# A decoder block on one core: the final norm moved into the last item of the expert stage

## The chip, the cores and the metric

The kernel runs on one core of a Trainium2 chip. The metric is the device time of one execution in microseconds (us). The comparison is with the kernel before on the same chip. TensorE is called PE here, VectorE DVE, ScalarE ACT, GpSimd POOL and SyncE SP; SP only issues transfers.

## What is computed

A decoder block for 1024 tokens of width 1024 in fp32: a mixer (short convolution, differential attention, cross-attention into a memory), then a feed-forward stage with 32 experts of which each token takes 4, then a last RMSNorm over the rows. What matters here is the end:

```python
x = x + mix @ w_mix_out[l]
h = rmsnorm(x, ffn_norm_g[l]).reshape(B * S, D)
x = x + moe_ffn(h, router_w[l], router_b[l], w_gate_up[l], b_gate_up[l],
                w_down[l], b_down[l]).reshape(B, S, D)
return rmsnorm(x, final_norm_g)
```

A token's row of the output is its residual row plus four gated expert results, divided by its root mean square and multiplied by the final gain.

## The kernel before

The block up to the router fills the first quarter of the time. The router writes, for every expert, a list of its tokens in DRAM (`list_d`), the residual rows to `acc_d` and the normed rows to `h_d`. After that comes the expert stage, cut into *items*. An item is one expert with up to 256 of its tokens, in one or two blocks of 128 rows; a second block of at most 64 rows is called "short". How many items there are depends on the routing, so a table in SBUF (`table`, made by DVE and turned by PE) holds for each item its expert, the start of its list and its size plus one; a size of zero says that there is no such item. The data here give 35 items, 0 to 34, and the last has one block.

Each engine has its own program. All of them run the same double loop: 12 groups of 4 places (`Fori(0, MAX_ITEMS // GROUP)`, then `Fori(0, GROUP)`). Each reads sizes from the table into registers (`value_load`, lines 635 and 639 to 641 on POOL, 997 to 1002 on PE) and skips a group or a place whose size is zero. `by_size` picks one of three bodies: one block, one and a short one, two blocks.

An item works on 12 weight units of 1 MB (`UNITS`): 0 to 3 for gate and up of the first half, 4 to 7 for the second half, 8 to 11 for the down projection, which go through a ring of 12 slots in SBUF (`ring`; unit u lives in slot `home(u)`, which is 4 for unit 0). Every fp32 unit is split in two parts for the matmuls: ACT copies the high part (`high_unit`, line 1150), DVE subtracts to get the low part (`low_unit`, line 1568), and PE does four k-steps of three matmuls of 512 columns (`use_unit`, line 938), with one more for the bias at the first half of a sum. PE raises `w_used` at each unit's end, and SP refills the slot with the same unit of the next item (line 528). Between these the activations are turned (line 922), split by `a_high` (line 1198) and `a_low` (line 1589), and at the end ACT scales the result by the gate into `y_rows` (`results`, line 1211) and raises `y_made`.

The order of work within an item is written out by hand for each engine (`item`, lines 963, 1216 and 1638). On ACT the end of it is: high parts 8 and 9, the next item's first x block, high parts 10 and 11, `a_high(1)`, the next item's units 0 to 2, `results`. On DVE it is: low part 9, the next item's x block, low part 10, `a_low(1)`, low part 11, the next item's units. PE needs high and low part 10 and `a_low(1)` for unit 10.

POOL gathers the rows of the item after next (line 603), and at an item's end adds `y_rows` into `acc_d` with an indirect DMA that adds, one block after the other (line 609). If there is no second block it sends a dummy transfer (line 660), so that the semaphores count alike. Then it moves the lists on (line 666), or, after the last item, raises `all_added` (line 681).

The final stage follows. SP waits for `all_added`, and loads the eight tiles of 128 residual rows (line 532) and the final gain (line 534). ACT takes the squares and the root of each tile (lines 1276, 1278), DVE the reciprocal and the scaling (lines 1694, 1695), and SP stores each tile (line 537). At the end every engine drains and meets the others at a barrier (line 89 of a helper).

Of the kernel before, what the change touches and what calls it, by code (L numbers as in the profile page):

```python
# [24 lines left out]
i32 = mybir.dt.int32  # L25
# [5 lines left out]
P = 128  # L31
D = 1024
# [35 lines left out]
SHORT = P // 2  # L68
LIST = EXPERTS * S
# [17 lines left out]
def hymba_kernel(nc, a, out):  # L87
    ctx = ExitStack()
    with ctx:
# [34 lines left out]

        def final_tile(t):

            return ring[:, t // 2, D * (t % 2):D * (t % 2) + D]
# [70 lines left out]
        def w_low_part(u):  # L198
# [50 lines left out]
        e_rstd = sb("e_rstd", [P, NT])  # L249
        h2T = wk[:, 5, :].rearrange("p (k t) -> p k t", k=KD)  # L250
# [23 lines left out]
        table_f = sb("table_f", [64, 3])  # L274
        table = sb("table", [3, 64], i32)
# [16 lines left out]
            "gain_in", "idx_in", "idx_moved", "idx_kept", "all_added", "pick_made",  # L292
# [13 lines left out]
        s_fout = sem("final_out")  # L306
        s_gf = sem("final_gain_in")
# [93 lines left out]
        def h_bank(half, k):  # L401

            return k if half == 0 else 4 + k % 4

# [7 lines left out]
        def _(sp):  # L412
# [129 lines left out]
        def _(pool):  # L542
# [69 lines left out]

            load_list(slice(0, CAP))
# [20 lines left out]
            with pool.Fori(0, MAX_ITEMS // GROUP) as group:  # L634
                size_group = pool.value_load(table[2:3, bass.ds(group * GROUP + 1, 1)], min_val=0, max_val=CAP + 1)
                with pool.If(size_group > 0):
                    with pool.Fori(0, GROUP) as place_in:
# [4 lines left out]
                        with pool.If(size_now > 0):  # L642
# [20 lines left out]
                            with pool.If(size_next > 0):  # L663
                                pool.wait_ge(s["idx_kept"], it + 1)
                                pool.sem_inc(s["pool_waited"], 1)
                                pool.tensor_copy(idx_now[:, :, :], idx_next[:, :, :]).then_inc(s["idx_moved"], 1)
                                pool.wait_ge(s["idx_moved"], it + 2)
                                pool.sem_inc(s["pool_waited"], 1)
                                with pool.If(size_far > 0):
                                    for b in range(BLOCKS):  # L670
                                        pool.wait_ge(s_gather[b], it * 16 + 48)
                                    pool.sem_inc(s["pool_waited"], 1)
                                    pool.tensor_copy(idx_next[:, :, :], idx_far[:, :, :]).then_inc(s["idx_kept"], 1)
                                    pool.wait_ge(s["idx_kept"], it + 2)
                                    first = pool.value_load(table[1:2, bass.ds(it + 4, 1)], min_val=0,
                                                            max_val=LIST + LIST_PAD - CAP)
                                    load_list(bass.ds(first, CAP))
                                with pool.Else():
                                    pool.sem_inc(s["idx_kept"], 1)
                            with pool.Else():  # L680
                                pool.sem_inc(s["all_added"], 1)
                            pool.sem_inc(s["pool_waited"], 1)


        @block.tensor
        def _(pe):
# [222 lines left out]
            pe.transpose(ps[0:3, 4, 0:64], table_f[:, :], ident[0:64, 0:64]).then_inc(s["tab_ps"], 1)  # L909
# [99 lines left out]
        def _(act):  # L1009
# [205 lines left out]

            def item(it, size_next, kinds):
                high_unit(it, 3)
# [13 lines left out]
                with act.If(size_next > 0):  # L1231
                    x_high(0, it + 1, "full")
# [3 lines left out]
                with act.If(size_next > 0):  # L1236
# [9 lines left out]
                if "short" not in kinds:  # L1246
                    act.sem_inc(s["rest_made"], 6)

# [14 lines left out]
            with act.Fori(0, MAX_ITEMS // GROUP) as group:  # L1263
                size_group = act.value_load(table[2:3, bass.ds(group * GROUP + 1, 1)], min_val=0, max_val=CAP + 1)
                with act.If(size_group > 0):
                    with act.Fori(0, GROUP) as place_in:
# [7 lines left out]
            for t in range(NT):  # L1274
                act.wait_ge(s_final[t], 16)
                act.activation(wk[:, 4, :], final_tile(t), ACT.Square, accum_out=e_ssq[:, t:t + 1]).then_inc(s["act_chain"], 1)
                act.wait_ge(s["act_chain"], 18 + t + 1)
                act.activation(e_std[:, t:t + 1], e_ssq[:, t:t + 1], ACT.Sqrt, scale=1.0 / D, bias=eps[:, :]).then_inc(s_fsq, 1)
# [3 lines left out]
        def _(dve):  # L1282
# [255 lines left out]
            link(dve.tensor_tensor(start, end, nch, ALU.subtract))  # L1538
            link(dve.tensor_scalar(tmp, end, jj, None, ALU.is_le))
# [21 lines left out]
            dve.tensor_copy(table[:, :], ps[0:3, 4, 0:64]).then_inc(s["tab_made"], 1)  # L1561
# [75 lines left out]

            def item(it, size_next, kinds):
                low_unit(it, 3)
# [11 lines left out]
                with dve.If(size_next > 0):  # L1651
# [68 lines left out]
```

## Time and profile before

| | us |
|---|---|
| median of 3 runs | 2256.92 (2256.70 to 2257.46) |
| the profiled execution | 2256.25 |
| its span, first to last instruction | 2254.6 |
| PE busy | 2141.4 (95%) |
| DVE busy | 1560.6 (69%) |
| ACT busy | 1334.9 (59%) |
| POOL busy | 349.7 (16%) |
| mean granted clock of PE | 0.980 |

Durations and points of time below are from the profiled execution, in us from the start of its span. The page of the profile gives sums over the whole span; for a change at the end of the program the chain of waits and the order of time in the last 75 us are the views to read. Lines such as L637 are lines of the kernel; an engine's name with a q behind it is its sequencer (register work, branches, waits).

### The profile page before, as it was taken

The page shows a single profiled execution, that of the slowest core. Times are in us where ns is not written, and L with a number is a line of the kernel's source. Part 1 is how long each engine was busy: PE and PEld are TensorE (multiplying, and loading weights), DVE is VectorE, ACT ScalarE, POOL GpSimd, SP SyncE. Part 2 cuts the span into 40 slices and gives each one's busy share as a digit, 9 for nine tenths or more (in the row PEclk, how much of TensorE's full clock was granted, in tenths as well). Part 3 has the DMA queues.
Part 4 walks back from the last instruction along what each step waited for, and adds up shares of the span by engine and source line. Part 5 has one row for each costly group of instructions (what it writes and reads, how often), then busy time and mean ns, then how long its engine had stood idle before and what let it go on. Part 6 is the DMA issues. An engine that isn't in the chain of part 4 may idle for free.

```text
span 2254.6 us, 34494 instructions
## 1 busy us (share of the span) xinstructions
PE 2141.4 (95%) x10722; PEld 1778.9 (79%) x10723; DVE 1560.6 (69%) x1652; ACT 1334.9 (59%) x1528; POOL 349.7 (16%) x306
## 2 busy tenths in 40 slices
PE   7999999895999999999999999999999999999993
PEld 6889767895778888878887878788888878888882
DVE  4411289666587577788669898977676888677764
ACT  5111179444465467677567777775556777566554
POOL 1000000023121012022112121221220122122100
PEclk9999999997899999999999999999999999999997
DMA  5111300434797689799879999996767999677854
GB/s 200 57 56 38 112 1 1 178 106 131 263 302 239 209 285 352 248 369 366 277 233 380 369 366 361 369 332 228 235 216 237 363 370 332 227 229 238 302 164 170
DMA packets 265149, 536.23 MB, mean 238 GB/s; under 512 B 14478, under 2 KB 31144, under 8 KB 265004
## 3 DMA queue, kind: packets, MB, share of 16 engines
q1 hardware_dynamic: 248332, 488.26, 61.3%
q0 software_dynamic: 16768, 47.31, 8.7%
q8 instruction: 32, 0.52, 0.1%
q14 instruction: 17, 0.14, 0.0%
HBM read 499.03 MB, written 36.49 MB: 238 GB/s over the span
## 4 chain that ended last, share of the span: by engine, by line
PE 83%; issue 6%; DVE 5%; ACT 3%; DMA 1%; POOL 0%; DVEq 0%; ACTq 0%; SPq 0%; POOLq 0%
PE ps L688 79%; PE ps L915 1%; ACT hT_hi L1150 1%; PE ps L922 1%; DVE hT_lo L1579 1%; DVE w_lo L1568 1%; PE ps L825 1%; ACT region_mem L1185 0%; DVE work L1619 0%; DVE hT_lo L1589 0%; PE ps L697 0%; ACT hT_lo L1198 0%; DVE weight_ring L1695 0%; DVE m_max L1355 0%; DVE work L1393 0%
## 5 line engine op out<-in xcount | busy, mean ns | idle before, releaser
L688 PE MATMUL ps<-hT_hi,hT_lo 128*128 128x512 f32 (+1 forms) x4256 | 1382.5, 388 | 13.4 <-DVE hT_lo L1589 12.5
L688 PEld LDWEIGHTS ps<-hT_hi,hT_lo 128*128 128x128 f32 x4256 | 796.3, 188 | 179.8 <-DVE w_lo L1568 18.4
L1150 ACT ACTIVATE hT_hi<-weight_ring 128x2048 fp32r<-128x2048 f32 x417 | 786.7, 1915 | 161.0 <-PE ps L688 104.7
L1568 DVE TENSOR_TENSOR slots_between<-weight_ring,hT_hi 128x2048 fp32r<-128x2048 f32 x245 | 552.1, 2285 | 117.5 <-ACT hT_hi L1150 116.9
L688 PE MATMUL ps<-slots_between,hT_lo 128*128 128x512 f32 x1344 | 524.6, 390 | 0.0
L1568 DVE TENSOR_TENSOR w_lo<-weight_ring,hT_hi 128x2048 fp32r<-128x2048 f32 x140 | 319.6, 2283 | 33.9 <-ACT hT_hi L1150 33.9
L688 PE MATMUL ps<-w_lo,hT_lo 128*128 128x512 f32 (+1 forms) x896 | 336.0, 375 | 0.0
L688 PEld LDWEIGHTS ps<-slots_between,hT_lo 128*128 128x128 f32 x1344 | 252.8, 188 | 53.6
L609 POOL DMA_INDIRECT residual_rows<-work,idx_now x48 | 121.9, 2540 | 472.0 <-ACT work L1211 245.6
L688 PEld LDWEIGHTS ps<-w_lo,hT_lo 128*128 128x128 f32 x896 | 168.8, 188 | 30.3
L603 POOL DMA_INDIRECT work<-normed_rows,idx_far x49 | 87.4, 1784 | 422.0 <-PE ps L915 246.3
L688 PE MATMUL ps<-mem_there,picked 128*128 128x512 f32 x288 | 123.2, 428 | 8.7 <-issue 5.8
L1589 DVE TENSOR_TENSOR hT_lo<-ps,hT_lo 128x512 fp32r<-128x512 f32 x96 | 58.3, 629 | 93.1 <-ACT hT_lo L1198 93.1
L1185 ACT ACTIVATE region_mem<-ps,limits 128x512 f32<-128x512 f32 x76 | 51.4, 685 | 113.6 <-PE ps L688 113.0
L1596 DVE TENSOR_TENSOR work<-ps,work 64x512 f32<-64x512 f32 x60 | 40.9, 681 | 111.9 <-ACT work L1169 60.0
L589 POOL DMA_INDIRECT expert_lists<-pay,dest_i x32 | 32.7, 1021 | 496.6 <-DVE dest_i L1494 489.3
L688 PE MATMUL ps<-hT_hi,w_hi 128*128 128x512 f32 x256 | 100.9, 394 | 6.3 <-DVE hT_lo L1309 6.3
L688 PE MATMUL ps<-hT_lo,w_hi 128*128 128x512 f32 x256 | 100.2, 391 | 0.0
L688 PE MATMUL ps<-hT_hi,w_lo 128*128 128x512 f32 x256 | 100.2, 391 | 0.0
L1334 DVE COPY weight_ring<-ps 128x512 f32<-128x512 f32 x18 | 12.4, 691 | 124.5 <-PE ps L688 124.4
L688 PE MATMUL ps<-last_slot,hT_lo 128*128 128x512 f32 (+1 forms) x256 | 87.2, 364 | 0.0
L1160 ACT ACTIVATE hT_lo<-ps 128x512 fp32r<-128x512 f32 (+1 forms) x96 | 48.1, 553 | 64.1 <-PE ps L915 64.1
(254 smaller groups left out, 2430.3 us busy)
## 6 DMA issues: line engine op xcount, KB each, us to landing
weight_ring<-in_w_gate_up SPq DMA_DIRECT2D x280, 1024.0 KB, 7.9
weight_ring<-in_w_down SPq DMA_DIRECT2D x140, 1024.0 KB, 5.4
weight_ring<-in_w_mix_in SPq DMA_DIRECT2D x10, 1024.0 KB, 11.0
weight_ring<-in_x SPq DMA_DIRECT2D x8, 512.0 KB, 9.5
weight_ring<-in_w_mix_out SPq DMA_DIRECT2D x4, 1024.0 KB, 5.1
work<-in_x SPq DMA_DIRECT2D x8, 512.0 KB
residual_rows<-work SPq DMA_DIRECT2D x8, 512.0 KB
normed_rows<-work SPq DMA_DIRECT2D x8, 512.0 KB
```

What stands on the lines that cost most here:

```text
L589: pool.indirect_dma_start(list_d[:, :], bass.IndirectOffsetOnAxis(ap=dest_i[:, i, c:c + 1], axis=0), pay[:, i, c, :], None).then_inc(s["li ...
L603: pool.indirect_dma_start(xg[rows, b, :], None, h_d[:, :], bass.IndirectOffsetOnAxis(ap=idx_far.bitcast(i32)[rows, b, 0:1], axis=0)).then_ ...
L609: pool.indirect_dma_start(acc_d[:, :], bass.IndirectOffsetOnAxis(ap=idx_now.bitcast(i32)[rows, b, 0:1], axis=0), y_rows[rows, b, :], None, ...
L688: return pe.matmul(o, l, r, start=first, stop=last)
L825: last = pe.transpose(ps[:, 4 + b // 4, P * (b % 4):P * (b % 4) + P], wk[:, 2 * (n % 2), P * b:P * b + P], ident[:, :])
L915: last = pe.transpose(ps[:, bank + half, P * k:P * k + P], xg[:, b, HALF * half + P * k:HALF * half + P * k + P], ident[:, :])
L1150: act.activation(w_high_part(u), ring[:, home(u), :], ACT.Copy).then_inc(s["w_high_made"], 1)
L1160: ins = act.activation(x_split[:, 4 * half:4 * half + 4, b, 0, cols], ps[:, bank + half, :].rearrange("p (k t) -> p k t", t=P)[:, :, cols] ...
L1185: ins = act.activation(sig_b[rows, b, :], gate_b[rows, b, :] if kind == "short" else ps[:, out_bank("g", c, b, kinds), :], ACT.Relu, scale ...
L1568: dve.tensor_tensor(w_low_part(u), ring[:, home(u), :], w_high_part(u).bitcast(f32), ALU.subtract)\
L1589: ins = dve.tensor_tensor(low_place(a_split[:, ks, b], kind), ps[:, turn_bank(c, b), :].rearrange("p (k t) -> p k t", t=P)[:, :, cols], a_ ...
L1596: dve.tensor_tensor(place, ps[0:SHORT, bank, :], place, ALU.add).then_inc(s["sum_made"], 1)
```

## The change

The loops of all engines now go on only while there is a *next* item, so they hold items 0 to 33. The last item has code of its own behind the loop, on each engine. A fourth row of the table holds its number, which each engine reads after the loop (`last_item`).

Within the last item nothing is prepared for a next one. In its place the final stage is done for the rows as they are without the last item:

- POOL raises `earlier_added` when it has left the loop, then gathers the last item's own rows of `acc_d` into `xg`.
- SP waits for that, then loads the eight residual tiles into the slots of units 0 to 3, each behind the `w_used` of its unit, and behind them the gain into the slot of unit 4.
- ACT does the squares of tiles 0 to 3 and one root for them before its high parts 10 and 11, and those of tiles 4 to 7 after `a_high(1)`. Both wait for the gain, whose slot's other half takes the unused output of the squares.
- DVE scales tiles 0 to 3 before low part 10, and tiles 4 to 7 after its share of the results.
- When y is there, DVE adds the gathered rows, ACT takes their squares and root, DVE scales them with the gain, and POOL scatters them over the output, after all eight stores have landed. The result of the last item is no longer added into `acc_d`.

The core of the diff:

```diff
         def final_tile(t):
-            return ring[:, t // 2, D * (t % 2):D * (t % 2) + D]
+            return ring[:, home(t // 2), D * (t % 2):D * (t % 2) + D]
+        def final_gain():
+            return ring[:, home(FINAL_GAIN_UNIT), 0:D]
+        def final_junk():
+            return ring[:, home(FINAL_GAIN_UNIT), D:2 * D]
...
+        def last_item(eng):
+            return eng.value_load(table[3:4, 0:1], min_val=0, max_val=MAX_ITEMS - 1)
...
-            sp.wait_ge(s["all_added"], 1)
+            k = last_item(sp)
+            sp.wait_ge(s["earlier_added"], 1)
             for t in range(NT):
+                sp.wait_ge(s["w_used"], k * 12 + (HI_SLOTS + t // 2 + 1))
                 sp.dma_start(final_tile(t), acc_d[P * t:P * t + P, :]).then_inc(s_final[t], 16)
-                if t == 0:
-                    sp.dma_start(wk[:, 5, :], a["final_norm_g"].partition_broadcast(P)).then_inc(s_gf, 16)
+            sp.wait_ge(s["w_used"], k * 12 + (HI_SLOTS + FINAL_GAIN_UNIT + 1))
+            sp.dma_start(final_gain(), a["final_norm_g"].partition_broadcast(P)).then_inc(s_gf, 16)
...
+            it = last_item(pool)
+            size_now = pool.value_load(table[2:3, bass.ds(it + 1, 1)], min_val=0, max_val=CAP + 1)
+            pool.sem_inc(s["earlier_added"], 1)
+            for b in range(BLOCKS):
+                pool.wait_ge(s_xturned[b], it + 1)
+            pool.sem_inc(s["pool_waited"], 1)
+            rows_gather(0)
+            by_second(pool, size_now, lambda kind: rows_gather(1, kind),
+                      lambda: pool.dma_start(nothing[0:1, 0, :], ident[0:1, 0:16]).then_inc(s_rows_in[1], 16))
+            pool.wait_ge(s["rows_made"], 1)
+            pool.wait_ge(s_fout, 16 * NT)
+            pool.sem_inc(s["pool_waited"], 1)
+            rows_scatter(0)
+            by_second(pool, size_now, lambda kind: rows_scatter(1, kind),
+                      lambda: pool.dma_start(nothing[0:1, 1, :], ident[0:1, 0:16]).then_inc(s_rows_out[1], 16))
+            for b in range(BLOCKS):
+                pool.wait_ge(s_rows_out[b], 16)
...
+            def final_squares(n, tiles):
+                act.wait_ge(s_gf, 16)
+                for t in tiles:
+                    act.wait_ge(s_final[t], 16)
+                    act.wait_ge(s["act_chain"], 18 + t)
+                    act.activation(final_junk(), final_tile(t), ACT.Square, accum_out=e_ssq[:, t:t + 1]).then_inc(s["act_chain"], 1)
+                act.wait_ge(s["act_chain"], 18 + tiles[-1] + 1)
+                cols = slice(tiles[0], tiles[-1] + 1)
+                act.activation(e_std[:, cols], e_ssq[:, cols], ACT.Sqrt, scale=1.0 / D, bias=eps[:, :]).then_inc(s_fsq, 1)
...
             def item(it, size_next, kinds):
...
                 up_rest(it, 1, kinds)
-                with act.If(size_next > 0):
+                if last:
+                    final_squares(0, FINAL_EARLY)
+                else:
                     x_high(0, it + 1, "full")
                 high_unit(it, 10)
                 high_unit(it, 11)
                 a_high(it, 1, kinds)
-                with act.If(size_next > 0):
+                if last:
+                    final_squares(1, FINAL_LATE)
+                else:
                     high_unit(it + 1, 0)
...
-                        with act.If(size_now > 0):
+                        with act.If(size_next > 0):
...
+            def final_norms(n, tiles):
+                dve.wait_ge(s_fsq, n + 1)
+                cols = slice(tiles[0], tiles[-1] + 1)
+                dve.reciprocal(e_rstd[:, cols], e_std[:, cols]).then_inc(s["final_rstd"], 1)
+                dve.wait_ge(s["final_rstd"], n + 1)
+                for t in tiles:
+                    dve.scalar_tensor_tensor(out=final_tile(t), in0=final_tile(t), scalar=e_rstd[:, t:t + 1], in1=final_gain(),
+                                             op0=ALU.mult, op1=ALU.mult).then_inc(s_fdone, 1)
...
+            def rows_finished(it, kinds):
+                dve.wait_ge(s["y_made"], it * 2 + 3)
...
                 low_unit(it, 9)
-                with dve.If(size_next > 0):
+                if last:
+                    dve.sem_inc(s_xlow[0], 1)
+                    final_norms(0, FINAL_EARLY)
+                else:
                     x_low(0, it + 1, "full")
-                with dve.Else():
-                    dve.sem_inc(s_xlow[0], 1)
                 low_unit(it, 10)
                 a_low(it, 1, kinds)
```

PE's loop and item are changed in the same way: the loop runs while there is a next item, and the last item follows it without the turns of a next item's rows.

## Rows read from the trace of the kernel before

**Rows 1.** The page: busy time of each engine.
```profile
PE 2141.4 (95%) x10722; PEld 1778.9 (79%) x10723; DVE 1560.6 (69%) x1652; ACT 1334.9 (59%) x1528; POOL 349.7 (16%) x306
```

**Rows 2.** Chain of waits, 2219 to 2230: start, us, what.
```profile
2219.36 0.70 ACT work L1211
...
2220.84 6.15 DMA residual_rows<-work,idx_now
...
2227.78 1.56 DMA nothing<-ident
```

**Rows 3.** Windows: stretch, busy us (instructions) per engine, PEclk, DMA share, GB/s.
```profile
2238.00:2240.00 2.00, 0.00 (x0) 0.00 (x0) 1.66 (x4) 1.97 (x5) 0.00 (x0) 0.50 1.03 420
```

**Rows 4.** POOL by source line: count, ns min/median/max, first and last start.
```profile
L666 POOL COPY idx_now<-idx_next x34: 177/184/2018, 653.3 to 2200.6; 128x4 f32<-128x4 f32 x34
...
L643 POOLq COMPARE_BRANCH  x35: 34/34/50, 589.0 to 2203.6; - x35
...
L637 POOLq FUSED_REGOPS  x36: 65/65/71, 587.0 to 2230.0; - x36
L637 POOLq ALU_OP  x36: 32/32/36, 657.5 to 2232.1; - x36
...
L641 POOLq SEQ_ASSERT  x36: 18/18/18, 588.9 to 2231.9; - x36
...
L89 POOLq DRAIN  x1: 5834/5834/5834, 2235.4 to 2235.4; - x1
```

**Rows 5.** SP's loads of the final tiles by source line, and issue to landing.
```profile
L532 SPq DMA_DIRECT2D weight_ring<-residual_rows x8: 357/460/652, 2229.6 to 2233.8; - x8
...
DMA to landing us min/median/max: 3.7/8.1/10.6
```

**Rows 6.** ACT in order of time, last item and final stage.
```profile
2202.21 7.32 ACT L1150 ACTIVATE hT_hi<-weight_ring 128x2048 fp32r<-128x2048 f32 x4
2210.22 0.60 ACT L1198 ACTIVATE hT_lo<-ps 128x512 fp32r<-128x512 f32 x1 [0.68 <-PE ps L922]
...
2233.36 1.06 ACT L1276 ACTIVATE work<-weight_ring 128x1024 f32<-128x1024 f32 x1 [13.31 <-DMA weight_ring<-residual_rows]
...
2234.53 1.28 ACT L1278 ACT_TABLE_LOAD   x1
2235.82 0.30 ACT L1278 ACTIVATE e_std<-e_ssq,eps 128x1 f32<-128x1 f32 x1
```

**Rows 7.** DVE in order of time, last item and final stage.
```profile
2212.69 0.69 DVE L1589 TENSOR_TENSOR hT_lo<-ps,hT_lo 128x512 fp32r<-128x512 f32 x1
2213.29 2.29 DVE L1568 TENSOR_TENSOR w_lo<-weight_ring,hT_hi 128x2048 fp32r<-128x2048 f32 x1
...
2236.43 1.28 DVE L1695 SCALAR_TENSOR_TENSOR weight_ring<-weight_ring,e_rstd,work 128x1024 f32<-128x1024 f32 x1
```

**Rows 8.** PE's sequencer by source line, columns as in rows 4.
```profile
L1005 PEldq EVENT_SEMAPHORE  x35: 51/51/51, 634.9 to 2216.0; - x35
...
L996 PEldq COMPARE_BRANCH  x12: 76/208/215, 803.4 to 2222.9; - x12
...
L377 PEldq COMPARE_BRANCH  x23: 65/169/4197, 571.3 to 2111.3; - x23
```

**Rows 9.** PE in order of time, first item and start of the last.
```profile
572.48 0.63 PE L688 MATMUL ps<-hT_hi,hT_lo 128*128 128x512 f32 x1
572.90 0.63 PE L688 MATMUL ps<-slots_between,hT_lo 128*128 128x512 f32 x1
...
575.42 0.39 PE L688 MATMUL ps<-slots_between,hT_lo 128*128 128x512 f32 x1
575.65 0.63 PE L688 MATMUL ps<-hT_hi,hT_lo 128*128 128x512 f32 x2
...
2183.05 0.39 PE L688 MATMUL ps<-mem_there,picked 128*128 128x512 f32 x1
```

**Rows 10.** Issue to landing of POOL's gathers (line 603).
```profile
DMA to landing us min/median/max: 3.9/6.4/8.8
```

More of the change, by code:

```diff
@@ L68 @@
 SHORT = P // 2
+FINAL_GAIN_UNIT = 4
+FINAL_EARLY, FINAL_LATE = range(0, 4), range(4, S // P)
 LIST = EXPERTS * S
@@ L273, in hymba_kernel @@
         t1 = sb("t1", [64, 16])
[L274 to L275 removed]
+        table_f = sb("table_f", [64, 4])
+        table = sb("table", [4, 64], i32)
         idx_next = sb("idx_next", [P, BLOCKS, 2])
@@ L306, in hymba_kernel @@
         s_fout = sem("final_out")
+        s_rows_in = [sem(f"rows_in{b}") for b in range(BLOCKS)]
+        s_rows_out = [sem(f"rows_out{b}") for b in range(BLOCKS)]
         s_gf = sem("final_gain_in")
@@ L685, in _ @@
+            for b in range(BLOCKS):
+                pool.wait_ge(s_rows_out[b], 16)
         @block.tensor
@@ L1269, in _ @@
                         size_next = act.value_load(table[2:3, bass.ds(it + 2, 1)], min_val=0, max_val=CAP + 1)
-                        with act.If(size_now > 0):
+                        with act.If(size_next > 0):
                             by_size(act, size_now, lambda kinds: item(it, size_next, kinds))
                             act.sem_inc(s["act_item"], 1)
[L1274 to L1278, printed above, removed]
+            it = last_item(act)
+            size_now = act.value_load(table[2:3, bass.ds(it + 1, 1)], min_val=0, max_val=CAP + 1)
+            by_size(act, size_now, lambda kinds: item(it, None, kinds))
         @block.vector
@@ L1538, in _ @@
             link(dve.tensor_tensor(start, end, nch, ALU.subtract))
+            link(dve.tensor_scalar(table_f[:, 3:4], end[:, EXPERTS - 1:EXPERTS], -1.0, None, ALU.add))
             link(dve.tensor_scalar(tmp, end, jj, None, ALU.is_le))
@@ L1636, in results @@
                     dve.tensor_scalar(place, place, idx_now[0:SHORT, b, 1:2], None, ALU.mult).then_inc(s["y_made"], 1)
+            def final_norms(n, tiles):
[8 more added lines that the diff above has]
+                dve.wait_ge(s["y_made"], it * 2 + 3)
+                for b, kind in enumerate(kinds):
+                    rows = rows_of(kind)
+                    dve.wait_ge(s_rows_in[b], 16)
+                    dve.tensor_tensor(xg[rows, b, :], y_rows[rows, b, :], xg[rows, b, :], ALU.add).then_inc(s["rows_summed"], 1)
+                for b, kind in enumerate(kinds):
+                    rows = rows_of(kind)
+                    dve.wait_ge(s["rows_std"], b + 1)
+                    dve.wait_ge(s["rows_summed"], b + 1)
+                    dve.reciprocal(rows_rstd[rows, b:b + 1], rows_std[rows, b:b + 1]).then_inc(s["rows_rstd"], 1)
+                    dve.wait_ge(s["rows_rstd"], b + 1)
+                    ins = dve.scalar_tensor_tensor(out=y_rows[rows, b, :], in0=xg[rows, b, :], scalar=rows_rstd[rows, b:b + 1],
+                                                   in1=final_gain()[rows, :], op0=ALU.mult, op1=ALU.mult)
+                ins.then_inc(s["rows_made"], 1)
             def item(it, size_next, kinds):
+                last = size_next is None
                 low_unit(it, 3)
@@ L1657, in item @@
                 low_unit(it, 11)
-                with dve.If(size_next > 0):
+                if not last:
                     low_unit(it + 1, 0)
@@ L1666, in item @@
                     dve.sem_inc(s["sum_made"], 6)
+                if last:
+                    final_norms(1, FINAL_LATE)
+                    rows_finished(it, kinds)
                 dve.sem_inc(s["dve_item"], 1)
@@ L1686, in _ @@
                         size_next = dve.value_load(table[2:3, bass.ds(it + 2, 1)], min_val=0, max_val=CAP + 1)
-                        with dve.If(size_now > 0):
+                        with dve.If(size_next > 0):
                             by_size(dve, size_now, lambda kinds: item(it, size_next, kinds))
                             dve.sem_inc(s["dve_item"], 1)
-            dve.wait_ge(s_gf, 16)
-            for t in range(NT):
-                dve.wait_ge(s_fsq, t + 1)
-                link(dve.reciprocal(e_rstd[:, t:t + 1], e_std[:, t:t + 1]))
-                dve.scalar_tensor_tensor(out=final_tile(t), in0=final_tile(t), scalar=e_rstd[:, t:t + 1], in1=wk[:, 5, :],
-                                         op0=ALU.mult, op1=ALU.mult).then_inc(s_fdone, 1)
+            it = last_item(dve)
+            size_now = dve.value_load(table[2:3, bass.ds(it + 1, 1)], min_val=0, max_val=CAP + 1)
+            by_size(dve, size_now, lambda kinds: item(it, None, kinds))
 _INS = ["x", "mem", "rel_bias", "attn_norm_g", "w_mix_in", "conv_w", "lambda_qk", "diff_subln_g", "mem_norm_g",
```

70 lines of the change are left out of this document (46 added, 24 removed).

## The prediction

> **What bounds the kernel now.** PE is busy for 95% of the span [rows 1], but it has nothing in the last stretch, and the change is about that stretch. So I read the end first. In the chain of waits [rows 2] ACT writes the last half of y at 2219.36, its scatter-add into the residual rows takes 6.15 us, a dummy transfer that stands in for the missing second block 1.56 us, and only then, 0.3 us after 2229.34, SP issues the loads of the final stage. From there to 2254.6 the DMA engines are the limit: a stretch of 2 us out of it has a DMA share above 1 at about 420 GB/s [rows 3], so a 512 KB tile takes 1.25 us, and 17 of them pass (8 tiles and the gain in, 8 tiles out). The tail behind PE is thus 35 us: 10 us of adding, 25 us of final stage. The change tries to place those 25 us beside the last item (35 items run: each but the last copies a list [rows 4], x34). What decides is when the loads may start, and what stands behind them in each engine's queue.
>
> **Step 1, when the loads start.** They now wait for "earlier_added", which POOL gives after it has left the loop. POOL reads the sizes of place 34 (the last item) and comes to that place's branch at 2203.6 [rows 4]. Before, it went in; now it is sent past. Then it walks a second empty place, three empty groups, and two register reads. The walk of before gives the prices [rows 4]: an empty place is 2230.0 to 2232.1 and its own branch and loop step, 2.3 us; from the last assertion of the empty place (2231.9) to the drain behind the loop (2235.4), three groups, 3.5 us; the three register reads of a place 1.9 us (2230.0 to 2231.9), so 0.65 us each. So 2203.5 + 2.3 + 3.5 + 2 x 0.65 = 2210.6. SP issues at 2210.8. The slots of units 0 to 4 are free by then (below), so their waits cost nothing.
>
> **Step 2, when the gain lands.** SP now issues eight tiles first and the gain ninth. Before, nine loads of the same size went out in a row, the last at 2233.8, and the longest landing is 10.6 us [rows 5]: the ninth is there 14.8 us after the first issue. That gives 2225.6. The new gather of the last item's rows (512 KB, POOL's queue) runs beside them: nothing if it takes idle moments, 1.3 us if it takes a full tile's turn; I take 0.4, since the first loads left the engines part idle: 2226.0. The Trainium skill ("DMA: Bandwidth & Descriptors", "Issuing engines are not separate DMA queues") says that transfers of all issuers interleave on the same 16 engines; by that rule the whole 1.3 us would be paid, and the share above 1 in [rows 3] agrees with it. The sum would be 0.9 us later.
>
> **Step 3, ACT in the last item.** This is the added wait that matters. final_squares(0) waits for the gain (its scratch is the other half of the gain's slot), and it stands in ACT's order before high parts 10 and 11 and a_high(1), which PE needs for the last two units. Without it ACT would go on after unit 9's high part. Now it waits until 2226.0. A square, its accumulator read, the table load and a root take 2233.36 to 2236.12 = 2.76 us [rows 6]; three more squares at 1.2 us each (2233.36 to the table load at 2234.53), 3.6. Squares ready at 2232.4. High 10, high 11 (1.83 us each by the four in 7.32 us) and a_high (0.6) follow: 2236.7.
>
> **Step 4, DVE.** final_norms(0) also stands before low part 10 and a_low(1). Four scalings at 1.2 us (1.28 each, and the next starts 0.09 before the end, as after the 0.69 at 2212.69) and 0.3 for the reciprocal [rows 7]: 2237.5. Low part 10 is 2.29, a_low 0.69: 2240.5. Low part 11: 2242.7, hidden behind unit 10.
>
> **Step 5, PE.** PE leaves the loop too. Its walk of before is 2216.0 to 2222.9 [rows 8]; with one more place (2.3) and two reads (1.5) up to 11 us pass before the last item, less what its queue still holds, so it starts between 2190 and 2194 in place of 2183.05 [rows 9]. Units 0 to 4 are 14 us of it (12 or 13 matmuls each at 0.23), used by about 2205 to 2208, before step 1 ends; unit 9 is done some 31 us after the start, by 2225 at the latest. Both losses are covered: PE waits until 2240.5 anyway, at least 15 us. If that cover were gone, 7 to 11 us would be paid. Then 24 matmuls at 0.23 = 5.5 us. The clock is a second cost: after the idle stretch of the first item matmuls ran at a pitch of 0.42 (half clock, 1.2 GHz) until about 575.4, for some 3.5 us, then at 0.23 [rows 9]. Eight of 24 at 0.2 more is 1.6 us (bounds: 0, and 4.8 if all 24 are slow). PE ends at 2247.8 with 0.2 for the last one's end.
>
> **Step 6, the last item's own rows.** y is written by 2248.5 (0.7, [rows 2]). final_norms(1) runs 2242.7 to 2247.9 on DVE, beside unit 11, and is not late. Then in series: the sum of y and the gathered rows, 128x1024 (no such row; between half of the 2.29 of a 128x2048 subtraction and the 1.28 of a scaling [rows 7]), 1.2; square and root without table load 1.5, reciprocal and scaling 1.6 by [rows 6, 7], with 0.2 for hand-overs: 2253.0. The stores of the late tiles are issued by 2248 and need some 4 us alone, so they are just in time.
>
> **Step 7, the scatter into the output.** Before, from the end of ACT's row (2220.06) to the landing (2226.99) is 6.9 us [rows 2], but that one adds. The new one only writes; a gather landed in 3.9 us at best [rows 10], 2.2 less than the 6.15. I take 6.9, the row that also writes to HBM by POOL's list: 2259.9. The dummy transfer now goes beside it.
>
> **Step 8, POOL's drain.** At the end of the program POOL needed 5.83 us for its drain, from 2235.4 [rows 4], though its last transfer had landed at 2229.34 [rows 2]. It was hidden behind SP's stores. Now POOL is the last engine, and nothing covers it. Bounds 0 and 5.8; I take 5.8, since it had nothing outstanding. With 0.5 for the branch before it and the closing semaphores the span ends at 2266.2.
>
> **Sum.** 2266.2 - 2254.6 = +11.6 us. The profiled execution took 2256.25 us, 1.65 around its span, and 0.67 under the median of 2256.92. Forecast 2256.25 + 11.6 = 2267.9. Added register work elsewhere (one DVE column, a fourth table row) is below 0.3 us, once. Inside the loop an If is gone; PE reads ahead there, so nothing is gained.
>
> **Rivals.**
> (a) The end on POOL is cheap: no exposed drain (-5.8) and a plain write at a gather's speed (-2.2). This gives a time of 2259.9. For: no row has either operation at the end of the chain. Against: the drain's row had no open work. 0.18.
> (b) The overlap works, faster than before. If the gain were there when ACT comes to it, PE would end about 36.3 us after 2190.5, at 2226.8; then 0.7 + 1.2 + 1.6 + 1.6 + 6.9 + 6.3 with small hand-overs gives 2245.2, a time of 2247. Every us of the gain's landing before 2226 moves the end by one; break-even with 2254.6 is a landing at 2214.4, thus a first load near 2199.7. POOL copies the list behind item 33's last add at 2200.6 [rows 4], so it can't. It needs (a) as well. 0.07.
> (c) New code is fetched cold. One branch of PE at the first item, past a body not yet run, took 4.197 us against a median of 0.169 [rows 8]. If POOL's way out of the loop costs the same, all of step 2 onwards moves: 2272. POOL's code behind the loop is short and straight, so 0.10. The Trainium skill ("Runtime: NRT & Kernel Launch", "Instruction fetch mechanics") says that fetch ahead is sequential and a taken branch out of the window waits for its page. By that rule POOL, which falls out of its loop, pays nothing, and the 4.2 us of PE agree.
>
> **How the numbers follow.** Forecast 0.62, (a) 0.18, (b) 0.07, (c) 0.10, other slower ends 0.03. About 0.2% (4.5 us) is what can be told from no change. (a) lies within it in most of its chance: same 0.15. (b), with 0.01 for a price of mine that is far too high: faster 0.08. The rest is slower: 0.77. The range goes from the low end of (a), with no slow clock, 2258, to (c) with 1.3 for the gather and a slower clock, 2275.
>
> **What would show it.** Step 1: the first final load is issued near 2210.8. Step 2: ACT's first final square starts near 2226, the gain being the last to land. Steps 3 to 5: an idle stretch of PE of 15 to 20 us between units 9 and 10, ended by DVE, with the granted clock at 0.5 when it resumes. Step 5: a gap of 7 us on PE before the last item. Step 8: a POOL drain of 5.8 us just before the end. It is wrong if ACT's high parts 10 and 11 come before 2220, if the loads start before 2205, or if the drain is short.

## The result, and the profile after

The changed kernel takes 2266.9 us (median of 6 runs, 2265.48 to 2268.76) against 2256.81 for the kernel before on the same chip (6 runs, 2255.33 to 2259.13). The ratio is 1.0041, 95% interval 1.0031 to 1.0051: slower by 10.1 us. The forecast was 2267.9. The profiled execution took 2268.76 us, with a span of 2267.1.

One thing told ahead of the prediction has to be put right first. The sentence there that PE's loop and item are changed in the same way is wrong. PE's program is the old one but for one table row more to transpose: PE still runs all 35 items in its loop, with the last among them. SP's loop is the old one too: it fetches weights for a next item and so asked for one before; behind it stand the new waits and loads. Only POOL, ACT and DVE now leave the loop ahead of the last item. What that does to step 5 stands further down.

The page of the changed kernel, busy time of each engine. Against [rows 1] PE has 6 us more, 4.8 of them in the last item, with the same 206 matmuls and more of them at the lower clock. POOL has 8 us more, 7.6 of them before the last item; the cause of these is open.

```profile
PE 2147.5 (95%) x10722; PEld 1782.4 (79%) x10723; DVE 1562.3 (69%) x1650; ACT 1333.4 (59%) x1525; POOL 357.7 (16%) x308
```

The loads of the final stage, SP in order of time (start, us, what, count); in [rows 5] they began at 2229.6:

```profile
2212.33 3.94 SPq L555 DMA_DIRECT2D weight_ring<-residual_rows  x8
2216.39 0.49 SPq L557 DMA_DIRECT2D weight_ring<-in_final_norm_g  x1
2236.03 13.92 SPq L560 DMA_DIRECT2D out_rows<-weight_ring  x8
```

They begin 17 us earlier, as the change says. ACT in order of time shows what that buys. After the arrow in brackets stands what ended the idle time before the instruction:

```profile
2196.20 5.51 ACT L1200 ACTIVATE hT_hi<-weight_ring 128x2048 fp32r<-128x2048 f32 x3 [8.61 <-issue]
...
2227.99 1.06 ACT L1271 ACTIVATE weight_ring<-weight_ring 128x1024 f32<-128x1024 f32 x1 [11.55 <-DMA weight_ring<-in_final_norm_g]
...
2232.87 1.28 ACT L1274 ACT_TABLE_LOAD   x1
2234.17 0.30 ACT L1274 ACTIVATE e_std<-e_ssq,eps 128x4 f32<-128x4 f32 x1
2234.37 3.69 ACT L1200 ACTIVATE hT_hi<-weight_ring 128x2048 fp32r<-128x2048 f32 x2
2237.97 0.57 ACT L1248 ACTIVATE hT_lo<-ps 128x512 fp32r<-128x512 f32 x1
```

ACT stands 11.55 us before its first final square, waiting for the gain, the ninth of nine loads. Its high parts 10 and 11, which PE needs, come only at 2234.37, behind squares, table load and root. The first line is the other new thing: 8.61 us without a releaser, in which ACT walks the rest of its loop and enters the code behind it. DVE goes the same way, 13.41 us until the root and then four scalings before low part 10:

```profile
2234.50 0.18 DVE L1719 RECIPROCAL e_rstd<-e_std 128x4 f32<-128x4 f32 x1 [13.41 <-ACT e_std L1274]
2234.72 4.87 DVE L1722 SCALAR_TENSOR_TENSOR weight_ring<-weight_ring,e_rstd 128x1024 f32<-128x1024 f32 x4
2239.51 2.28 DVE L1646 TENSOR_TENSOR w_lo<-weight_ring,hT_hi 128x2048 fp32r<-128x2048 f32 x1
2241.71 0.68 DVE L1667 TENSOR_TENSOR hT_lo<-ps,hT_lo 128x512 fp32r<-128x512 f32 x1
```

And PE, which answers to [rows 9]: no gap where the last item begins (2186.12), one of 5.56 us before its unit 3, one of 18.11 us before unit 10, and matmuls of unit 10 at the slow pitch:

```profile
2186.12 0.39 PE L738 MATMUL ps<-mem_there,picked 128*128 128x512 f32 x1
...
2200.49 0.80 PE L738 MATMUL ps<-hT_hi,hT_lo 128*128 128x512 f32 x1 [5.56 <-DVE slots_between L1646]
...
2242.54 0.77 PE L738 MATMUL ps<-hT_hi,hT_lo 128*128 128x512 f32 x1 [18.11 <-DVE hT_lo L1667]
2243.10 0.63 PE L738 MATMUL ps<-w_lo,hT_lo 128*128 128x512 f32 x1
...
2248.22 0.43 PE L738 MATMUL ps<-w_lo,hT_lo 128*128 128x512 f32 x1
```

The windows of that stretch (columns as in [rows 3]). Unit 9 has ended at 2224.4. In the windows from 2224 to 2227 the granted clock is still 1.00, in the one from 2227 to 2228 it is 0.90, and from there until 2248.3 it is 0.50, 1.2 of 2.4 GHz; then it is 1.00 again.

```profile
2227.80:2248.30 20.50, 5.76 (x14) 4.54 (x15) 13.73 (x12) 15.17 (x23) 0.00 (x0) 0.50 0.33 131
2248.30:2251.00 2.70, 2.62 (x12) 1.83 (x10) 1.29 (x2) 0.60 (x2) 0.00 (x0) 1.00 1.02 410
```

The chain of waits of the changed kernel puts it in one view, from the gain's load on (start, us, what): one load of 11.58 us, squares, scalings, 24 matmuls, then the item's own rows in series, the scatter and a dummy transfer.

```profile
2216.39 11.58 DMA weight_ring<-in_final_norm_g
2227.99 1.16 ACT weight_ring L1271 x2
...
2235.92 2.70 DVE weight_ring L1722 x3
...
2242.54 8.40 PE ps L738 x24
2250.96 0.70 ACT work L1261
2251.68 1.24 DVE work L1730
2253.00 1.16 ACT weight_ring L1281 x2
...
2254.71 1.30 DVE work L1737
...
2256.97 1.02 POOL out_rows L644
2257.99 0.55 POOL nothing L730
```

Last, POOL's closing line, by source line (count, ns, first and last start), which answers to the drain in [rows 4]:

```profile
L92 POOLq DRAIN  x1: 5993/5993/5993, 2260.9 to 2260.9; - x1
```

The two profiled spans differ by 12.5 us, the medians by 10.1. Of the 12.5, 3.1 arose before the last item: ACT's first work for it (`picked`) starts at 2172.44 in the profile of before and at 2175.52 in that of after. In the profiles of five variants below, in which nothing ahead of it differs from the changed kernel, the same point lies between 2172.48 and 2177.49, so it wanders by some 5 us between executions. From that point to the end of the span it is 82.2 us before and 91.6 after, +9.4, close to the 10.1 between the medians. I use this "tail" below where two profiles are compared.

### The profile page after: what moved, and what is told of

Read it like the earlier page. It is cut to its first block, busy times and chain, and to the rows that moved or that the text cites. A ratio compares the mean times of both kernels' runs of the same rounds, so it can differ in the third digit from the quotient of the medians.

```text
span 2267.1 us, 34284 instructions
## 1 busy us (share of the span) xinstructions
PE 2147.5 (95%) x10722; PEld 1782.4 (79%) x10723; DVE 1562.3 (69%) x1650; ACT 1333.4 (59%) x1525; POOL 357.7 (16%) x308
## 4 chain that ended last, share of the span: by engine, by line
PE 82%; issue 7%; DVE 5%; ACT 3%; DMA 1%; POOL 0%; ACTq 0%; SPq 0%; DVEq 0%; POOLq 0%
PE ps L738 78%; ACT hT_hi L1200 1%; PE ps L965 1%; PE ps L972 1%; DVE hT_lo L1657 1%; DVE w_lo L1646 1%; PE ps L875 1%; DMA weight_ring<-in_final_norm_g 1%; DVE hT_lo L1667 0%; ACT region_mem L1235 0%; DVE work L1697 0%; DMA weight_ring<-in_w_mix_in 0%; ACT hT_lo L1248 0%; DVE m_max L1432 0%; DVE work L1470 0%
## 5 line engine op out<-in xcount | busy, mean ns | idle before, releaser
L738 PEld LDWEIGHTS ps<-hT_hi,hT_lo 128*128 128x128 f32 x4256 | 799.6, 189 | 205.5 <-DVE w_lo L1646 36.8
```

The lines of the kernel that those rows point to most:

```text
L738: return pe.matmul(o, l, r, start=first, stop=last)
```

## The experiments

Theory: the loads could start 17 us earlier, but early final work was put into ACT's and DVE's order ahead of parts that PE needs, behind the slowest load, so PE stood 18 us; and POOL, now last, exposes a drain of 6 us. Rivals: the matmuls would have been late anyway (start-up, clock); the drain waits for transfers; the walk out of the loop is what costs. Four runs undo one cost each and one joins them; the others ask why the last item has code of its own behind the loop. Each variant is told as an edit of the changed kernel. The first four were timed together, with the kernel before at 2258.36 us.

**The gain first.** SP's two lines for the gain go ahead of the loop over the tiles.

```
             sp.wait_ge(s["earlier_added"], 1)
+            sp.wait_ge(s["w_used"], k * 12 + (HI_SLOTS + FINAL_GAIN_UNIT + 1))
+            sp.dma_start(final_gain(), a["final_norm_g"].partition_broadcast(P)).then_inc(s_gf, 16)
...
-            sp.wait_ge(s["w_used"], k * 12 + (HI_SLOTS + FINAL_GAIN_UNIT + 1))
-            sp.dma_start(final_gain(), a["final_norm_g"].partition_broadcast(P)).then_inc(s_gf, 16)
```

> Edit: SP loads the gain ahead of the eight tiles instead of behind them; nothing else. Theory (ACT's wait for the ninth landing holds back high parts 10 and 11 and with them PE): the gain and tiles 0 to 3 are there some 10 us after the first issue instead of 15.6, ACT's squares of tiles 0 to 3 end near 2224 instead of 2232.9, PE's idle stretch before unit 10 falls from 18.1 to about 10 us, and the end moves by the same 8 to 9 us: a time of about 2258.3. Rival (the end is set by the 17 transfers of 512 KB, whatever their order): unchanged, 2267.

Measured: 2258.51 us, ratio to the kernel before 1.0001 (0.9991 to 1.001). That is 9.9 us less than the changed kernel, each taken against the kernel before as it ran beside it (+10.1 and +0.2). The lines of this variant, ACT and PE in order of time:

```profile
2217.70 1.06 ACT L1271 ACTIVATE weight_ring<-weight_ring 128x1024 f32<-128x1024 f32 x1 [0.57 <-issue]
2219.55 1.06 ACT L1271 ACTIVATE weight_ring<-weight_ring 128x1024 f32<-128x1024 f32 x1 [0.70 <-DMA weight_ring<-residual_rows]
...
2233.65 0.77 PE L738 MATMUL ps<-hT_hi,hT_lo 128*128 128x512 f32 x1 [8.55 <-DVE hT_lo L1667]
```

The wait for the gain is gone and PE's gap halves, from 18.11 to 8.55; what is left of it is the early squares and scalings themselves. The place of one load in a queue was worth the whole loss. With the gain out of the way ACT waits for the tiles instead (0.70 us in the second line).

**The early final work behind what PE needs.** In ACT the squares of tiles 0 to 3 go behind a_high(1), in DVE their scalings go behind the last low part. The loads stay in the order of the change.

```
 ACT:
-                if last:
-                    final_squares(0, FINAL_EARLY)
-                else:
+                if not last:
                     x_high(0, it + 1, "full")
                 high_unit(it, 10)
                 high_unit(it, 11)
                 a_high(it, 1, kinds)
                 if last:
+                    final_squares(0, FINAL_EARLY)
                     final_squares(1, FINAL_LATE)
 DVE: final_norms(0, FINAL_EARLY) in the same way, to ahead of final_norms(1, FINAL_LATE)
```

> Edit: ACT does all eight squares behind a_high(1), DVE all eight scalings behind its share of the results; loads as in the changed kernel. Theory: PE has no idle stretch between units 9 and 10 (below 2 us) and ends near 2231 instead of 2250.9, but the squares still start when the gain lands (near 2228), now with results and the last rows behind them: end 6 to 7 us earlier, a time of about 2260.4. Rival (PE's idle stretch is what the change costs): all 18 us of it come back, about 2249. Rival (it costs nothing, POOL's last steps set the end alone): unchanged, 2267.

Measured: 2262.16 us, ratio 1.0012 (1.0003 to 1.0021), 6.3 us less than the change. PE and ACT of this variant (PE's second line is the start of unit 9):

```profile
2199.98 0.79 PE L738 MATMUL ps<-hT_hi,hT_lo 128*128 128x512 f32 x1 [5.54 <-DVE slots_between L1645]
2221.59 0.50 PE L738 MATMUL ps<-mem_there,picked 128*128 128x512 f32 x1 [0.42 <-DVE w_lo L1645]
```
```profile
2227.44 1.06 ACT L1271 ACTIVATE weight_ring<-weight_ring 128x1024 f32<-128x1024 f32 x1 [5.65 <-DMA weight_ring<-in_final_norm_g]
```

PE has no gap before unit 10 any more: the 37 matmuls of units 9 to 11 follow each other at 0.23 us from 2221.59 to 2230.28. So the whole 18.11 us came from the work that stood ahead of PE's parts; how long that work took hung on the gain, as the variant before this one shows. But all 18 don't come back: the squares still can't start before the gain at 2227.44, and they now stand ahead of the item's results on ACT. Two thirds of what PE regained was paid again behind it.

**The signal earlier.** POOL signals "earlier_added" in the place of the last item, before it walks out of the loop.

```
                                 pool.sem_inc(s["idx_kept"], 1)
+                                pool.sem_inc(s["earlier_added"], 1)
                             pool.sem_inc(s["pool_waited"], 1)
...
-            pool.sem_inc(s["earlier_added"], 1)
```

> Edit: POOL raises the signal for the loads inside the loop, in the branch that is taken when no item after next exists, right behind the last add, instead of behind the loop. Theory (POOL's way out of the loop, about 9 us of register work, delays the loads, the gain and so PE): first load near 2203 instead of 2212.3, gain near 2219, time about 2257.7, as in the run with the gain first but by another cause. Rival (loads started earlier only wait for slots or share the engines with the last adds): gain after 2225 and 2265 or more.

Measured: 2257.12 us, ratio 0.9989 (0.998 to 0.9998), 11.3 us less than the change. SP and ACT of this variant; ACT no longer stands before its first square:

```profile
2205.13 3.99 SPq L555 DMA_DIRECT2D weight_ring<-residual_rows  x8
2210.90 0.34 SPq L557 DMA_DIRECT2D weight_ring<-in_final_norm_g  x1
```
```profile
2219.28 1.06 ACT L1271 ACTIVATE weight_ring<-weight_ring 128x1024 f32<-128x1024 f32 x1
```

The first load goes out at 2205.13 in an execution whose `picked` was at 2177.49: 27.6 us behind it, where the change needed 36.8. So POOL's walk cost 9.2 us of start. The gain landed at 2219.26. Between SP's two lines lie 1.8 us in which SP waited for the gain's slot, so the gain itself could not have gone out earlier than this. That slot is freed by PE's unit 4, which comes behind the gap before unit 3 (5.54 us here): once the loads start this early, ACT's walk holds back the gain, which it does not in the changed kernel.

**The drain.** SP waits for the last scatter, and POOL ends behind its issue.

```
-            for b in range(BLOCKS):
-                pool.wait_ge(s_rows_out[b], 16)
...
             sp.wait_ge(s_fout, 16 * NT)
+            for b in range(BLOCKS):
+                sp.wait_ge(s_rows_out[b], 16)
```

> Edit: SP and not POOL waits for the landing of the last scatter, so POOL's drain starts when the scatter is issued. Theory (the drain is about 6 us long whatever is outstanding): it starts near 2258.6 instead of 2260.9, the end comes 2.3 us earlier, a time of about 2264.7. Rival (the drain waits for POOL's own transfers): 0, 2267, or the drain gets longer by the same 2.3 us.

Measured: 2264.39 us, ratio 1.0029 (1.002 to 1.0039), 4.1 us less than the change; in the profiles the tail went from 91.6 to 88.4. Of these 3.2 us, 2.3 lie behind the scatter's issue, which is what was expected; 0.8 lie ahead of it, where this edit changes nothing. The medians differ by 1.8 us more than the landing; no profile shows where that lies, and the executions of this variant spread from 2262.51 to 2268.52. POOL of this variant, in order of time and by source line:

```profile
2253.51 1.02 POOL L646 DMA_INDIRECT out_rows<-work,idx_now  x1 [41.38 <-DVE work L1737]
2254.51 0.57 POOL L732 DMA_DIRECT2D nothing<-ident  x1
```
```profile
L92 POOLq DRAIN  x1: 6815/6815/6815, 2254.3 to 2254.3; - x1
```

POOL's last instruction ends at 2255.08 and the drain at 2261.1, 6.0 us later. With nothing outstanding it took 5.99 in the change and 5.83 in [rows 4]. Here the scatter was under way when it began (it landed at 2256.9), and it took no longer from the last instruction. So it has a length of its own, as far as two cases can tell (the joined variant below has the second, 6.0 us as well), and running it beside the landing saves the landing.

**All four together.** The four edits above in one kernel (the kernel before took 2257.21 us beside it).

> Edit: gain first, signal inside the loop, squares and scalings behind a_high(1) and the results, SP waits for the last scatter; ACT and DVE still walk out of the loop. Theory: no idle stretch of PE before unit 10, PE ends near 2231; then ACT's eight squares and two roots (12 us) and the last rows follow in series: last scatter issued near 2243, end near 2251 where the changed kernel had 2267, a ratio of 0.997 to before. Rival (the single gains overlap, since A and C gave 9 us each of the same wait): no better than C, 0.999.

Measured: 2252.33 us, ratio 0.9979 (0.997 to 0.9988): 4.9 us faster than the kernel before, the only variant clearly on that side. From its profile, DVE and POOL in order of time:

```profile
2226.03 4.87 DVE L1721 SCALAR_TENSOR_TENSOR weight_ring<-weight_ring,e_rstd 128x1024 f32<-128x1024 f32 x4
2230.91 0.18 DVE L1718 RECIPROCAL e_rstd<-e_std 128x4 f32<-128x4 f32 x1
2231.13 4.87 DVE L1721 SCALAR_TENSOR_TENSOR weight_ring<-weight_ring,e_rstd 128x1024 f32<-128x1024 f32 x4
2235.92 1.22 DVE L1729 TENSOR_TENSOR work<-work 128x1024 f32<-128x1024 f32 x1
```
```profile
2241.19 1.02 POOL L646 DMA_INDIRECT out_rows<-work,idx_now  x1 [29.37 <-DVE work L1736]
```

The start of the chain of waits of the same profile:

```profile
2193.17 1.92 ACT hT_hi L1200
...
2197.45 11.40 PE ps L738 x37
...
2219.30 1.16 ACT weight_ring L1271 x2
```

Together they save 15.0 us of the change, where the four alone add up to 31.6: three of them shorten the same wait. ACT's walk, which ends at 2193.17, now stands in the chain, and no load does. ACT's first square follows a_high without a wait, and SP even stood 6.0 us for the slot of the gain. So one of the two edits that bring the gain earlier might have been enough beside the new order; no run has it so. What is late now is DVE: PE's last matmul ends at 2227.9, ACT writes the item's results behind its squares, by 2232.1, and the sum then waits for the last of eight scalings until 2235.92. To finish the item's own rows ahead of the late scalings would be the next step; it was not tried.

**The last item inside the loop.** Why does the change put that item's code behind the loop, at the price of the walk? Here ACT and DVE hold it inside, as a second branch of each place.

```
-                size_group = act.value_load(... group * GROUP + 2 ...)
+                size_group = act.value_load(... group * GROUP + 1 ...)
...
-                        with act.If(size_next > 0):
-                            by_size(act, size_now, lambda kinds: item(it, size_next, kinds))
-                            act.sem_inc(s["act_item"], 1)
-            it = last_item(act)
-            size_now = act.value_load(...)
-            by_size(act, size_now, lambda kinds: item(it, None, kinds))
+                        with act.If(size_now > 0):
+                            with act.If(size_next > 0):
+                                by_size(act, size_now, lambda kinds: item(it, size_next, kinds))
+                                act.sem_inc(s["act_item"], 1)
+                            with act.Else():
+                                by_size(act, size_now, lambda kinds: item(it, None, kinds))
 DVE: the same
```

> Edit: ACT and DVE have the last item's code in its place inside the loop, so they don't walk out of the loop ahead of it; POOL, SP and the order of the final stage as in the changed kernel. Theory (ACT's walk of 8.6 us causes PE's gap of 5.6 us ahead of unit 3 and a slow clock behind it, but PE waits 18 us for the gain later, which covers both): the gap at unit 3 is gone, the gap before unit 10 grows by about 7 us to 25, and the end stays, a ratio of 1.004 to before as in the changed kernel. Rival (the walk is part of the loss): 7 us earlier, a ratio near 1.001.

Measured: 2705.6 us, ratio 1.1985 (1.1964 to 1.2007). No expectation had this: 448 us more than the kernel before. Its waits (who waited, for whom: us in total, times, longest) and the instruction queue of its page:

```profile
ACT L1200 <- issue: 526.6, 35, 21.5
PEld ps L738 <- DVE slots_between L1645: 386.5, 34, 16.6
```
```profile
q14 instruction: 412, 3.38, 0.4%
```

ACT stands 15 us on average in each of the 35 items for nothing that the profile names (1.8 in the changed kernel, 63.5 in total), and PE waits behind it. Part of the 448 us is the lower clock behind these stands: the mean granted clock of the profiled execution is 0.906, in the changed kernel 0.976. The queue that brings instructions moved 412 packets, against these 22 in the changed kernel (17 in the kernel before; a second one, q8, moved 32 in every kernel):

```profile
q14 instruction: 22, 0.18, 0.0%
```

My reading is that the loop's body, with the branch that is taken only once in it, no longer stays where the engine holds its code, and is fetched anew in every turn. The same two edits on top of the four gave it again:

> Edit: the four edits together with the last item's code in its place for ACT and DVE. Theory (with the wait for the gain gone, nothing covers ACT's walk, and its price comes to the end): PE goes through without a gap and ends near 2223, ACT's squares start near 2214, the end comes 6 to 7 us before that of the run with four edits, near 2244, a ratio of 0.994 to before. Rival (ACT's squares and DVE's scalings, not the walk, set the end): within 2 us of the run with four edits.

Measured: 2696.45 us, ratio 1.1939 (1.1921 to 1.1957), with 412 packets again. The price of the walk, which this pair was made to separate, can't be had this way.

**One engine at a time** (the kernel before took 2258.37 us beside them). First DVE alone inside the loop, then ACT alone.

> DVE alone keeps the last item's code inside its loop, as a second branch of each place; ACT's stays behind the loop. When both engines had it inside, the time was 2706 us, and the waits showed ACT idle for 526.6 us at the first high part of its units without any wait that the profile shows, DVE only 66.2. Theory (the fetch of instructions that cost 450 us belongs to ACT, whose loop body grew past what it holds): this one costs nothing, 2266.9 us, ratio 1.004 within 0.002, ACT's 8.6 us without a releaser before unit 3 of the last item still there, no more instruction packets than the changed kernel within a few tens. Rival (either engine's growth is enough, or the two share what is fetched): between 2350 and 2700 us.

Measured: 2565.78 us, ratio 1.1338 (1.1306 to 1.137). The theory that only ACT's code is too long falls. Its waits and queue:

```profile
DVE slots_between L1646 <- issue: 424.3, 33, 17.9
```
```profile
q14 instruction: 206, 1.69, 0.2%
```

> ACT alone keeps the last item's code inside its loop, DVE's stays behind the loop. Theory (ACT's growth is what cost 450 us): about 2700 us, ratio near 1.195, some 400 instruction packets, ACT idle for about 500 us without a releaser at its high parts. Rival (DVE's growth did it): 2258 to 2267 us, with ACT's 8.6 us before unit 3 gone. Second rival (each engine's growth costs its part): about 2480 us.

Measured: 2690.5 us, ratio 1.1897 (1.1875 to 1.1919).

```profile
ACT L1200 <- issue: 521.4, 35, 22.3
```
```profile
q14 instruction: 229, 1.87, 0.2%
```

Either engine's growth is enough. The packets add up (184 and 207 over the changed kernel, 390 for both), the times don't (+307, +432, +448). That fits ACT and DVE fetching side by side, with PE waiting for the later one; no run separates it. Per item that is 5 to 6 packets of 8 KB and a stand of 12.9 us on DVE (424.3 / 33) or 14.9 on ACT (521.4 / 35) that the profile gives no reason for. The Trainium skill ("Runtime: NRT & Kernel Launch", "Instruction fetch mechanics") says that each engine holds a small window of code, that fetch ahead is sequential, and that a taken branch out of the window waits for the page it leads to. The packets of these traces agree: 17 for the whole of the kernel before, 206 and more once the body has grown. At which size it tips no run shows, nor whether it is the loop's jump back or the jump over the added branch that leaves the window.

## Why the prediction came out

The time was within 1.0 us. The mechanism was right in what the loss is made of, wrong in how PE enters the last item; that the sum came so close is in part luck. The steps, counted from `picked` so that the 3.1 us of start-up don't blur them:

| step | predicted us | measured us |
|---|---|---|
| `picked` to the first load (1) | 38.4 | 36.8 |
| to the gain's landing (2) | 15.2 | 15.6 |
| to the early roots (3) | 6.4 | 6.5 |
| to PE's unit 10 (3, 4) | 8.1 | 8.1 |
| 24 matmuls (5) | 7.3 | 8.4 |
| own rows finished (6) | 5.2 | 5.1 |
| scatter to landing (7) | 6.9 | 4.5 |
| to the end of the span (8) | 6.3 | 6.6 |
| sum | 93.8 | 91.6 |

The sum is 2.2 us too long for the tail; with the 3.1 us that this execution lost before it, its span came out 0.9 us above the forecast (12.5 against 11.6). Of the medians the forecast is 1.0 us above the measured one. The luck is twofold: the terms' errors of -1.6, +0.5, +1.1 and -2.4 us cancel in part, and the start-up of the profiled execution hides the rest in the span.

**Step 1** was right. POOL copies the list at 2201.77 and signals at 2212.20, 10.4 us where 10.0 was forecast. That the distance from `picked` is shorter comes from the copy itself: 26.2 us behind it, 28.1 in the kernel before. In all six profiles with the change's last item behind the loop it is 26.2 to 26.8. In the one profile of before, POOL's last adding scatter ahead of the copy took 2.89 us to issue, in these six 1.57; that is most of it. Why it took longer there is open; of the 9.4 us it takes off 2.

**Steps 2 to 4** were right to 0.5 us, and they are what the loss is made of. That the gain stands last (a_gain_first) and that ACT and DVE have the early work in front of PE's parts (b_squares_behind) were each shown by a run without it. The forecast that transfers interleave, and that the new gather costs part of a tile's turn, fits: 15.6 us for nine loads and a gather, between 15.2 and the 16.1 of the full turn.

**Step 5** is the step that failed, in its first half. It let PE leave the loop, and forecast a gap of 7 us or more before the last item. PE enters the last item without a gap at 2186.12. The gap is 5.56 us, before unit 3, and it comes from ACT's walk (8.61 us without a releaser, then DVE's slots_between). I had misread whose program the change touches. The cover was costed rightly all the same: the gap was hidden by the later wait of 18.11 us. Units 0 to 4 were used by about 2208, behind that gap, and the loads began at 2212.33, so it didn't hold them back either. The second half, a slow clock after the stand, was right in kind and mis-sized: it held for 13 of the 24 matmuls and not 8, so 8.4 us where 7.3 were forecast. The row it was read from showed 3.5 us at the lower clock after an idle stretch; here it was 5.7.

**Step 6** was right. **Step 7** is a mis-sized term: I took 6.9 us, the row of a scatter that adds; the one that only writes landed 4.5 us after the rows were ready, nearer to the 3.9 of the best gather [rows 10], which I had named as the lower end. **Step 8** was right: the drain is exposed and took 5.99.

Of the rivals, (a) fell by its larger half (the drain is there) and held in its smaller one. (b), an overlap that works, fell in this kernel by the gain's landing at 2227.97. Its break-even, a landing at 2214.4 and so 42.0 us behind `picked`, was about right: with the gain landed 41.1 us behind it (the gain first) and 41.8 (the signal earlier) the variants came out 0.2 us above and 1.2 below the kernel before. In the first of them ACT then waited for tiles and not for the gain, so its agreement is looser than it looks. (c), cold code on POOL, fell for POOL; but code that has to be fetched is a real price on this chip, at a place where I hadn't looked.

Open: what ACT's walk costs by itself. In the change it is hidden. In the joined variant the 5.56 us gap of PE is still there, nothing later on PE covers it, and the walk stands in the chain of waits. An estimate from that gap, with eight slow matmuls behind it (0.2 us more each), is 5 to 7 us, but no run removed it.

## What to carry over

When final work is moved beside the last item, each engine works in its program's order: the moved instructions must stand behind everything that the bound engine still needs, and the operand they wait for must be loaded first, not last. Four small edits, three of order and one of who waits at the end, turned a loss of 10 us into a gain of 5 without touching the idea. Look also at who ends the program after the change, and count the size of a loop's body on every engine before putting a rarely taken branch in it.

## What the runs showed of the hardware

- POOL's drain at the end of the program takes 5.83 to 5.99 us with nothing outstanding, and ends 6.0 us after POOL's last instruction also when a scatter is still on its way (two profiles). In the kernel before it lay beside SP's last stores; in the changed one it is the end of the span.
- A loop body that has grown by one branch on DVE or on ACT costs 8.5 us (DVE: 297 / 35) or 12.1 us (ACT: 422 / 35) per item here against the changed kernel; the whole kernel takes 13 to 20% longer than the kernel before. The signs in the profile are idle time without a releaser and the packets of the instruction queue: 206 to 412 in place of 22.
- The indirect write without addition landed 3.5 us after POOL's line for it (3.2 to 3.5 in all six profiles), the adding one of [rows 2] 6.15.
- After a stand of 18 us the granted clock stayed at 0.50 for 5.7 us of matmuls, 13 of 24; after one of 5.56 us the first eight matmuls were slow as well, until 2203.9 (granted clock 0.50 in 2200.4 to 2203.9).
